# A two-block transformer on one core: the order of the delta-rule inverses, the keys and the top-k searches in the mixers

## Chip, cores, metric

One core of one Trainium2 chip runs the whole program in one launch. The metric is the device time in microseconds (us). The engines are TensorE (PE, with its weight loads PEld), VectorE (DVE), ScalarE (ACT), GpSimd (POOL) and the DMA queue that SyncE (SP) issues.

## What is computed

A first block of two layers (a banded attention and a SwiGLU; a forgetting attention and a mixture of experts) is followed by a second block of two layers, each a hybrid mixer and a gated MLP. Only the mixers are touched. A mixer takes T = 272 tokens (16 meta tokens and 256 real ones) and computes, cut to what matters:

```
q, k, v = silu(causal_conv4(proj))            # 4 heads of 128 each
q = l2norm(q) * 128**-0.5;  k = l2norm(k)
gated delta rule per chunk:                   # decay g, beta from projections
    m   = strict_lower(beta * (k k^T) * decay)
    u,w = solve(I + m, [beta v, beta exp(g) k])
    v'  = u - w S;   o = (q exp(g)) S + (q k^T decay) v'
    S   = S exp(g_last) + (k exp(g_last - g))^T v'
o_a = rms_norm(o) * silu(z)
sparse attention:
    score = sum_h relu(iq_h . ik) * iw_h      # 8 heads of 64
    keep the 64 best real keys of each query, and the 16 meta keys
    o_b = softmax(rope(rms(q)) . rope(rms(k))) v
y = sigmoid(gate_a) * (o_a @ w_a) + sigmoid(gate_b) * (o_b @ w_b);  out = y @ w_out
```

## The kernel before

**Weights.** All weight matrices pass in a fixed order, the list `plan`, through five ring buffers of 1 MB. Every piece (a chunk) of the mixer holds 256 columns for 1024 inputs. ScalarE copies it to a rounded half `wH` (`high`, L1215), VectorE subtracts that from it, which leaves `ringL` (`low`, L1780; a split), and TensorE takes three products of halves for every product. `take` on each engine does these cuts up to two chunks ahead. A chunk is two keys of 128 output features (`product`, L473), each 8 x 3 products of 128x128 by 128x272 into one PSUM bank.

**Strands.** A mixer's middle part is written as strands, Python generators which yield at the end of each turn. `weave` (L153) goes round them, one turn each, and so writes out one engine's instructions; every engine has its own copy of each strand, with the yields placed so that the turns of the engines match. Engines run their instructions in that order and wait on semaphores.

```
def weave(strands):
    while strands:
        strands = [x for x in strands if next(x, 0) is None]
...
weave([projections(), delta_a(), delta_b(), attention()])
```

`until(key)` makes a strand yield until another has put the key into `done`. The strands of before are:

- `projections` (L837, L1483, L2230): six chunks with a convolution (queries 0 and 1, keys 2 and 3, values 4 and 5), then kik, two qb, two iq, two zz, and after `until(("o", 2))` eight gate chunks. A chunk takes four turns.
- `delta_a` (L1046): the scalars; the norms of the 8 heads of queries and keys after chunk 3 (`normed`); then tile 0 (16 tokens) and after it tile 1 (128 tokens): inverse, values, advance.
- `delta_b` (L1054): tile 2 (128 tokens), inverse and values from the norms on; its advance after `("o", 1)`; then the norm of the outputs.
- `attention` (L1071, L2455): from the end of iq on, norm and rotation of the index key and queries; for each of two tiles, the index scores, then eight rounds of MAX8 and MATCH_REPLACE8; between the two tiles the norm and the rotation of qb and kb; then twelve units (4 heads x 3 tiles) of softmax attention.

**Inverse** (L903, L1571, L2315, L2610). I + M is inverted for the four heads of a tile side by side. The start is Gd, its sums `cum` and `kk` on TensorE, M and D by logarithm and exponential, M's transpose, and X and XT for blocks of two. Then each level doubles the block: GpSimd masks the transpose (CT), TensorE forms Y = CT x X, ScalarE copies it to Yb, TensorE forms dXT and dX, VectorE subtracts both. A tile of 128 has six such levels, tile 0 three. One level takes four turns.

**Values and advance.** Transposes of v and k, the products q k, u and w; then v' = u - wS, the output and the state S, which goes from tile to tile.

**PSUM.** Eight banks are given out in rotation (`Slots`, L103); `keep=True` holds one until `give`. A taker waits until what the bank held before is read.

Of the kernel before, what the change touches and what calls it, by code (L numbers as in the profile page):

```python
# [9 lines left out]
ALU = mybir.AluOpType  # L10
# [29 lines left out]
    ("lm", 896), ("lmt", 896), ("colsel", 15), ("inv1", 1), ("eps5", 1), ("eps6", 1),  # L40
# [118 lines left out]
def build(nc, a):  # L159
    ctx = ExitStack()  # L160
    with ctx:
# [20 lines left out]
        small_w = sb("small_w", [128, 96])  # L182
        base = (nc.sbuf_base + 31) // 32 * 32
# [53 lines left out]
        sc_ = Stage(sem, "delta_scalars")  # L237
        da = Stage(sem, "delta_a", "pe act dve pool")
# [13 lines left out]
        for s_ in (mem, start, rope, swa, att, mixo, ln, ffn, fox, router, dense, moe, rms, pj, sc_, da, db, ix, tail):  # L252
            every += s_.all
# [164 lines left out]
        score, work = ar.area(S), ar.area(S)  # L418
# [23 lines left out]
        mx8 = sm[:, 472:480]  # L442
# [6 lines left out]
        mix_of = {"a": (da, set_a), "b": (db, set_b)}  # L449

        def tensor_program(pe):
# [374 lines left out]
            def mixer(L):  # L826
# [10 lines left out]
                def projections():  # L837
# [4 lines left out]
                    for c in range(6):  # L842
                        yield from pair(c, "conv", pj.dve)
                        if c in (3, 5):
                            yield
                            done.add(("conv", c))
                    yield from pair(0, "kik", pj.act)
                    for c in range(2):
                        yield from pair(c, "qb", pj.act)
                    for c in range(2):  # L850
                        yield from pair(c, "iq", pj.act)
                    done.add("attention")
                    for c in range(2):
                        yield from pair(c, "zz", pj.act)
                    yield from until(("o", 2))
# [3 lines left out]
                def col_stats(steps, name, n, src):  # L859

                    bank = PB.take(pe, (name, L), (steps.act, (name, "root", L)), keep=True)
                    for i in range(n):
# [3 lines left out]
                        if i % 2:  # L866
# [5 lines left out]
                def spread(steps, name, n, i, end):  # L872
                    bank = PB.take(pe, (name, "spread", L, i), end)
                    pe.wait_ge(*steps.dve.at((name, "root", L)))
                    mm(bank[:, 0:T2], C("ident", i, 1, n).to_broadcast([n, 128]), roots.of((name, L))[0:n, :], True,
                       True).then_inc(*steps.pe.up((name, "spread", L, i)))
# [17 lines left out]
                def normed():  # L894
                    yield from until(("conv", 3))
                    yield from col_stats(sc_, "qk", 8, None)
                    for i in range(8):
                        spread(sc_, "qk", 8, i, (sc_.dve, ("qk normed", L, i)))
                        if i % 2:
                            yield  # L900
                    done.add("qk")

                def inverse(t, which):  # L903
                    st, (Gd, EG, Mm, DT, MT, X, XT, Yb, CT) = mix_of[which]
# [3 lines left out]
                    bank = PB.take(pe, ("cum", L, t), (st.act, ("EG", L, t)), keep=True)  # L908
# [8 lines left out]
                    pe.wait_ge(*sc_.dve.at(("qk normed", L, 7)))  # L917
# [18 lines left out]
                    levels = 7 if n == 128 else 4  # L936
                    for l in range(1, levels):
# [10 lines left out]
                        yield  # L948
# [6 lines left out]
                        if l < levels - 1:  # L955
                            bank = PB.take(pe, ("dX", L, t, l), (st.dve, ("X", L, t, l)), keep=True)
                            b5 = four(bank[:, :])
                            for h in range(4):
                                ins = mm(b5[0:n, h, 0:n], XT[0:n, h, 0:n], Yb[0:n, h, 0:n], h == 0, h == 3,
# [1895 lines left out]
```

## Time and profile before

| | us |
|---|---|
| median of 3 runs | 2624.61 (2621.23 to 2634.22) |
| the profiled execution, its own time | 2624.92 |
| its span in the trace | 2622.8 |
| PE, DVE, ACT, POOL busy | 2398.1, 1776.6, 1315.6, 40.6 |

The span runs from the first to the last instruction of the trace; some 2 us of the time lie around it. Busy time is the union of an engine's instructions. The granted clock is the TensorE clock as a share of 2.4 GHz, and has two levels, 1.2 and 2.4 GHz. A line of the trace has the start, the duration, the engine, the source line (often a helper: L455 is every matrix product but the transposes, which are L463), the operation and its tiles; x8 means eight in a row. A product of plain float32 leaves two records, one of rounded halves leaves one. Tile W stands for all big work buffers, rX, sq and kv for others in which the strands keep matrices.

### The profile page before, as it was taken

The page shows a single profiled execution, that of the slowest core. Times are in us where ns is not written, and L with a number is a line of the kernel's source. Part 1 is how long each engine was busy: PE and PEld are TensorE (multiplying, and loading weights), DVE is VectorE, ACT ScalarE, POOL GpSimd, SP SyncE. Part 2 cuts the span into 40 slices and gives each one's busy share as a digit, 9 for nine tenths or more (in the row PEclk, how much of TensorE's full clock was granted, in tenths as well). Part 3 has the DMA queues.
Part 4 walks back from the last instruction along what each step waited for, and adds up shares of the span by engine and source line. Part 5 has one row for each costly group of instructions (what it writes and reads, how often), then busy time and mean ns, then how long its engine had stood idle before and what let it go on. Part 6 is the DMA issues. An engine that isn't in the chain of part 4 may idle for free.

```text
span 2622.8 us, 35504 instructions
## 1 busy us (share of the span) xinstructions
PE 2398.1 (91%) x15008; PEld 2132.6 (81%) x15008; DVE 1776.6 (68%) x2425; ACT 1315.6 (50%) x1620; POOL 40.6 (2%) x50
## 2 busy tenths in 40 slices
PE   6989999868999999999996898799999898799999
PEld 6679989567888888888885887688999787688999
DVE  5755553747888898898896547655774557656773
ACT  4554443426777776776775433244443433243442
POOL 0000000000000000000000001000000001000000
PEclk9989999878999999999998888799999889799999
DMA  7225444026999999999994221034545221043544
GB/s 249 81 85 189 164 158 146 1 81 234 360 340 340 364 340 335 366 344 331 364 345 171 97 90 40 1 129 136 176 158 191 90 88 49 1 129 129 177 152 138
DMA packets 162373, 482.16 MB, mean 184 GB/s; under 512 B 8992, under 2 KB 102304, under 8 KB 130976
## 3 DMA queue, kind: packets, MB, share of 16 engines
q1 hardware_dynamic: 162208, 479.83, 51.8%
q8 instruction: 120, 1.97, 0.3%
q14 instruction: 45, 0.37, 0.0%
HBM read 478.75 MB, written 1.05 MB: 183 GB/s over the span
## 4 chain that ended last, share of the span: by engine, by line
PE 81%; DVE 11%; ACT 5%; issue 1%; SPq 1%; DMA 0%; DVEq 0%; ACTq 0%
PE pb L455 79%; ACT wH L1213 2%; PE pb L463 2%; DVE ringL L1759 2%; DVE W L1768 1%; DVE rX L1768 1%; DVE TM L1774 1%; DVE sq L1759 1%; ACT L1210 1%; DVE W L1759 0%; DVE W L2489 0%; DVE rX L1762 0%; DVE nL L1759 0%; DVE sm L1895 0%; ACT W L1210 0%
## 5 line engine op out<-in xcount | busy, mean ns | idle before, releaser
L1759 DVE TENSOR_TENSOR ringL<-ring,wH 128x2048 fp32r<-128x2048 f32 (+1 forms) x467 | 1036.7, 2222 | 458.3 <-ACT wH L1213 457.9
L1213 ACT ACTIVATE wH<-ring 128x2048 fp32r<-128x2048 f32 (+1 forms) x467 | 866.4, 1857 | 509.0 <-PE pb L455 483.0
L455 PE MATMUL pb<-nH,wH 128*128 128x272 f32 (+1 forms) x2056 | 617.2, 300 | 34.9 <-DVE nL L1759 34.9
L455 PE MATMUL pb<-nL,wH 128*128 128x272 f32 (+1 forms) x2056 | 602.4, 293 | 0.0
L455 PE MATMUL pb<-nH,ringL 128*128 128x272 f32 (+1 forms) x2056 | 602.2, 293 | 0.0
L455 PEld LDWEIGHTS pb<-nH,wH 128*128 128x128 f32 x2056 | 403.1, 196 | 46.3 <-issue 43.4
L455 PEld LDWEIGHTS pb<-nL,wH 128*128 128x128 f32 x2056 | 403.1, 196 | 1.1
L455 PEld LDWEIGHTS pb<-nH,ringL 128*128 128x128 f32 x2056 | 403.4, 196 | 0.0
L455 PE MATMUL pb<-wH,xgH 128*128 128x512 f32 x704 | 284.6, 404 | 4.8 <-DVE ringL L1759 4.8
L455 PE MATMUL pb<-wH,xgL 128*128 128x512 f32 x704 | 280.6, 399 | 0.0
L455 PE MATMUL pb<-ringL,xgH 128*128 128x512 f32 x704 | 278.2, 395 | 0.0
L455 PEld LDWEIGHTS pb<-wH,xgH 128*128 128x128 f32 x704 | 132.7, 189 | 35.6 <-issue 4.8
L455 PEld LDWEIGHTS pb<-wH,xgL 128*128 128x128 f32 x704 | 132.3, 188 | 31.1
L455 PEld LDWEIGHTS pb<-ringL,xgH 128*128 128x128 f32 x704 | 132.9, 189 | 30.1
L455 PE MATMUL pb<-hL,wH 128*128 128x272 f32 (+1 forms) x528 | 150.9, 286 | 0.0
L455 PE MATMUL pb<-hH,ringL 128*128 128x272 f32 (+1 forms) x528 | 150.8, 286 | 0.0
L455 PE MATMUL pb<-hH,wH 128*128 128x272 f32 (+1 forms) x528 | 150.8, 286 | 0.0
L455 PE MATMUL pb<-wH,hgH 128*128 128x512 f32 x352 | 112.6, 401 | 0.0
L455 PE MATMUL pb<-W 128*128 128x128 f32 (+3 forms) x576 | 104.8, 328 | 6.3 <-ACT W L1213 5.8
L455 PE MATMUL pb<-ringL,hgH 128*128 128x512 f32 x352 | 110.2, 394 | 0.0
L455 PE MATMUL pb<-wH,hgL 128*128 128x512 f32 x352 | 110.0, 393 | 0.0
L1213 ACT ACTIVATE W<-pb 128x256 f32<-128x256 f32 (+4 forms) x108 | 39.5, 381 | 122.9 <-PE pb L455 96.3
(241 smaller groups left out, 3311.3 us busy)
## 6 DMA issues: line engine op xcount, KB each, us to landing
ring<-w_exp_in SPq DMA_DIRECT2D x176, 1024.0 KB, 4.9
ring<-w_exp_out SPq DMA_DIRECT2D x88, 1024.0 KB, 5.0
ring<-w_up SPq DMA_DIRECT2D x44, 1024.0 KB, 4.8
ring<-w_in SPq DMA_DIRECT2D x28, 1024.0 KB, 5.1
ring<-w_ffn_in SPq DMA_DIRECT2D x22, 1024.0 KB, 4.8
ring<-w_down SPq DMA_DIRECT2D x32, 704.0 KB, 4.0
ring<-w_out SPq DMA_DIRECT2D x16, 1024.0 KB, 5.4
ring<-w_gate SPq DMA_DIRECT2D x16, 1024.0 KB, 5.4
```

The lines of the kernel that those rows point to most:

```text
L455: return pe.e.matmul(out, lhsT, rhs, start=start, stop=stop, **kw)
L463: return pe.e.transpose(out, in_, C("ident", 0, n, n))
L1210: return act.e.activation(out, x, func, **kw)
L1213: return act.e.activation(out, x, ACT.Copy, **kw)
L1759: return dve.e.tensor_tensor(out, x, y, op)
L1768: return dve.e.scalar_tensor_tensor(out=out, in0=x, scalar=s, in1=y, op0=o1, op1=o2)
L1774: return dve.e.reciprocal(out, x)
```

## The change

The strands become `delta(0)`, `delta(1)`, `delta(2)`, `norms`, `queries`, `attention` and `projections`, in this order within a turn. Tile 0 gets semaphores (`dm`) and small buffers of its own; 768 columns of constants that nothing reads are taken out of the pack and the buffer `extra` of the same size is added. The three inverses start together when the keys are normed, tile 2 one turn later. A level takes two turns. The key chunks come first, the queries next, with norms of their own. `iq` comes before `qb`. The values of tiles 1 and 2 start after tile 0's output; the state is formed ahead of the output. The norm and rotation of qb and kb is a strand of its own beside the searches; both tiles' scores come first and the two searches alternate step by step. Rotations come two to a turn. Tile 0's dX shares a PSUM bank with its dXT, and its EG, kb, w and qe, which are not used, are left out.

```diff
-    ("lm", 896), ("lmt", 896), ...
+    ("lm", 128), ("lmt", 896), ...
-            for c in (8, 0, 1, 2, 3, 4, 5, 13, 9, 10, 11, 12, 6, 7):
+            for c in (8, 2, 3, 0, 1, 4, 5, 13, 11, 12, 9, 10, 6, 7):
-        score, work = ar.area(S), ar.area(S)
+        score, work = [ar.area(S), extra[:, 256:512]], [ar.area(S), extra[:, 512:768]]
...
# TensorE, projections
-                    for c in range(6):
+                    for c, part in ((2, 0), (3, "k"), (0, 0), (1, "q"), (4, 0), (5, "v")):
                         yield from pair(c, "conv", pj.dve)
-                        if c in (3, 5):
+                        if part:
                             yield
-                            done.add(("conv", c))
+                            done.add(("conv", part))
                     yield from pair(0, "kik", pj.act)
                     for c in range(2):
+                        yield from pair(c, "iq", pj.act)
+                    done.add("iq")
+                    for c in range(2):
                         yield from pair(c, "qb", pj.act)
-                    for c in range(2):
-                        yield from pair(c, "iq", pj.act)
-                    done.add("attention")
+                    done.add("qb")
...
+                def norms():
+                    for part, first in (("k", 4), ("q", 0)):
+                        yield from until(("conv", part))
+                        yield from col_stats(sc_, part, 4, lambda i: (sc_.dve, (part + " normed", L, i)))
+                        done.add(part)
...
# TensorE, a level of the inverse: two yields taken out
                         ins.then_inc(*st.pe.up(("Y", L, t, l)))
                         yield
                         PB.give(("Y", L, t, l))
-                        yield
                         bank = PB.take(pe, ("dXT", L, t, l), (st.dve, ("XT", L, t, l)), keep=True)
...
+                            if t:
+                                bank = PB.take(pe, ("dX", L, t, l), (st.dve, ("X", L, t, l)), keep=True)
+                                b5 = four(bank[:, :])
+                            else:
+                                b5 = b4[:, :, 64:128]
...
                         PB.give(("dXT", L, t, l))
-                        yield
...
+                def delta(t):
+                    if t == 0:
+                        yield from scalars()
+                    yield from until("k")
+                    if t == 2:
                         yield
+                    yield from inverse(t)
+                    if t:
+                        yield from until(("o", 0))
+                    yield from values(t)
+                    if t:
+                        yield from until(("o", t - 1))
+                    yield from advance(t)
+                    if t == 2:
+                        yield from col_stats(db, "o", 4, lambda i: (db.dve, ("o normed", L, i)))
...
# ScalarE, start of the inverse: exp of M ahead of the wait for DT
+                    act.wait_ge(*st.dve.at(("log M", L, t)))
+                    f(Mm[0:n, :, 0:n], Mm[0:n, :, 0:n], ACT.Exp, scale=-1.0).then_inc(*st.act.up(("exp M", L, t)))
                     act.wait_ge(*st.dve.at(("DT", L, t)))
...
# VectorE, attention: both searches
+                    for r in range(8):
+                        nxt = work if r % 2 else keep
                         dve.wait_ge(*ix.dve.last())
+                        for z in range(2):
+                            dve.e.max(mx8[z], cur[z]).then_inc(*ix.dve.up())
                         dve.wait_ge(*ix.dve.last())
+                        for z in range(2):
+                            dve.e.match_replace(nxt[z], mx8[z], cur[z], -3e38).then_inc(*ix.dve.up())
+                        cur = nxt
+                        yield
...
-                weave([projections(), delta_a(), delta_b(), attention()])
+                weave([delta(0), delta(1), delta(2), norms(), queries(), attention(), projections()])
```

## Rows read from the trace of the kernel before

**Rows 1.** The page: its span and busy times with shares.
```profile
span 2622.8 us, 35504 instructions
...
PE 2398.1 (91%) x15008; PEld 2132.6 (81%) x15008; DVE 1776.6 (68%) x2425; ACT 1315.6 (50%) x1620; POOL 40.6 (2%) x50
```
**Rows 2.** Busy times by stretch: us, PE, PEld, DVE, ACT, POOL, clock, DMA share, GB/s.
```profile
1453.00:1760.00 307.00, 268.88 (x1788) 239.71 (x1786) 190.07 (x409) 114.81 (x198) 14.05 (x15) 0.86 0.23 72
2050.00:2354.00 304.00, 262.18 (x1793) 234.91 (x1791) 190.31 (x409) 115.63 (x199) 14.05 (x15) 0.89 0.23 73
...
1540.00:1570.00 30.00, 30.00 (x287) 28.90 (x286) 12.07 (x14) 9.51 (x15) 3.90 (x5) 1.00 0.35 106
...
1600.00:1660.00 60.00, 43.19 (x256) 35.34 (x252) 49.18 (x125) 16.90 (x37) 6.55 (x6) 0.82 0.03 10
1660.00:1690.00 30.00, 25.82 (x125) 21.87 (x126) 17.12 (x50) 7.77 (x22) 0.00 (x0) 0.67 0.00 1
```
**Rows 3.** The chain of waits from 1600 to 1660 us, shares by line.
```profile
by line: DVE sq L1759 12.7%; DVE W L1768 11.7%; DVE W L1759 11.7%; PE pb L455 10.9%; DVE W L2489 10.7%; DVE sm L2487 8.7%; DVE W L1762 6.4%; issue 4.8%; ACT L1210 4.3%; DVE TM L1759 3.5%; DVE TM L1774 3.1%; ACT rX L1210 2.7%; ACT TM L1210 1
```
**Rows 4.** VectorE in order of time: two splits among the gates.
```profile
1743.04 2.29 DVE L1759 TENSOR_TENSOR ringL<-ring,wH 128x2048 fp32r<-128x2048 f32 x1 [1.51 <-ACT wH L1213]
...
1749.06 2.29 DVE L1759 TENSOR_TENSOR ringL<-ring,wH 128x2048 fp32r<-128x2048 f32 x1 [1.51 <-ACT wH L1213]
```
**Rows 5.** TensorE in order of time: dXT and dX of a level of tile 2.
```profile
1555.62 2.05 PE L455 MATMUL pb<-W 128*128 128x128 f32 x16
```
**Rows 6.** VectorE in order of time: the subtractions of two successive levels of tile 2.
```profile
1547.83 1.28 DVE L1759 TENSOR_TENSOR W<-W,pb 128x512 f32<-128x512 f32 x2 [1.64 <-PE pb L455]
...
1557.71 1.28 DVE L1759 TENSOR_TENSOR W<-W,pb 128x512 f32<-128x512 f32 x2 [1.64 <-PE pb L455]
```
**Rows 7.** ScalarE and VectorE in order of time: table load and reciprocal of the norms.
```profile
1499.98 1.28 ACT L1210 ACT_TABLE_LOAD   x1
...
1502.21 1.83 DVE L1774 RECIPROCAL TM<-TM 8x272 f32<-8x272 f32 x1
```
**Rows 8.** VectorE groups of 1453 to 1760: busy us (overlaps once), mean ns, idle us before.
```profile
L1768 DVE SCALAR_TENSOR_TENSOR W<-pb,sm,pk 128x128 f32<-128x128 f32 x8 | 2.2, 342 | 0.2 <-PE pb L455 0.2
...
L1759 DVE TENSOR_TENSOR sq<-pk,sq 128x512 f32<-128x512 f32 x2 | 1.4, 691 | 0.1
```
**Rows 9.** VectorE in order of time: convolution of the third and fourth key.
```profile
1469.69 3.03 DVE L1768 SCALAR_TENSOR_TENSOR W<-pb,pk,W 128x271 f32<-128x271 f32 x6
```
**Rows 10.** VectorE groups from 1600 to 1690: busy us, mean ns, idle us before.
```profile
L1768 DVE SCALAR_TENSOR_TENSOR W<-TM,sm,W 128x256 f32<-128x256 f32 x14 | 7.6, 540 | 0.4
L2487 DVE MAX8 sm<-W 128x8 f32<-128x256 f32 x16 | 6.8, 424 | 0.3
L2489 DVE MATCH_REPLACE8 W<-sm,W 128x256 f32<-128x256 f32 x16 | 6.5, 408 | 0.0
...
L2489 DVE MATCH_VALUE_LOAD W<-sm,W 128x8 f32 x16 | 1.5, 92 | 0.5
```
**Rows 11.** VectorE in order of time: the last two steps of a rotation.
```profile
1645.80 0.43 DVE L1759 TENSOR_TENSOR W<-W,pk 128x272 f32<-128x272 f32 x1
1646.26 0.44 DVE L1759 TENSOR_TENSOR W<-W,TM 128x272 f32<-128x272 f32 x1
```
**Rows 12.** TensorE in order of time: products and transposes of attention units.
```profile
1701.08 0.50 PE L463 MATMUL pb<-pk,W 128*16 128x128 f32 x3
1701.51 1.12 PE L455 MATMUL pb<-W,TM 16*128 16x128 f32 x6
1702.47 0.62 PE L455 MATMUL pb<-W 128*128 128x272 f32 x2
```
**Rows 13.** DMA issues: the pack, KB, median us to landing.
```profile
pk<-pack SPq DMA_DIRECT2D x1, 3127.5 KB, 17.0
```
**Rows 14.** GpSimd and VectorE in order of time: a mask and a rotation step beside it.
```profile
1643.54 1.09 POOL L2620 TENSOR_TENSOR kv<-sq,pk 128x512 f32<-128x512 f32 x1 [4.98 <-PE pb L455]
1643.75 1.18 DVE L1759 TENSOR_TENSOR W<-W,pk 128x272 f32<-128x272 f32 x1
```

More of the change, by code:

```diff
@@ L892, in scalars, with inverse @@
                     yield
[L894 to L904, printed above, removed]
+                def norms():
[3 more added lines that the diff above has]
+                        done.add(part)
+                def inverse(t):
+                    st, (Gd, EG, Mm, DT, MT, X, XT, Yb, CT) = delta_of[t], inverse_of[t]
                     t0, t1 = tiles[t]
@@ new lines, in turned2, with queries @@
+                def turned2(name, src, rot):
+                    bank = PB.take(pe, ("turned", L, name), (ix.dve, ("turned", L, name)), keep=True)
+                    mm(bank[:, 0:T2], C(rot), src, True, True).then_inc(*ix.pe.up(("turned", L, name)))
+                def queries():
+                    yield from until("qb")
+                    yield from col_stats(ix, "qb", 5, lambda i: (ix.dve, ("qb normed", L, i)))
+                    yield
+                    pe.wait_ge(*ix.dve.at(("qb normed", L, 4)))
+                    for names in ((0, 1), (2, 3), (4,)):
+                        for i in names:
+                            turned2(("qb", i), qb[:, i, :] if i < 4 else kb_, "rota")
+                        yield
+                        for i in names:
+                            PB.give(("turned", L, ("qb", i)))
+                    done.add("queries")
@@ L1560, in scalars, with norms, inverse @@
                     yield
[L1562 to L1572 removed]
+                def norms():
+                    for part, first in (("k", 4), ("q", 0)):
+                        yield from until(("conv", part))
+                        yield from col_stats(sc_, part, 4, lambda i: qkv[:, first + i, :], 1.0,
+                                             lambda i: pj.act.at(("conv silu", L, first + i)))
+                        done.add(part)
+                def inverse(t):
+                    st, (Gd, EG, Mm, DT, MT, X, XT, Yb, CT) = delta_of[t], inverse_of[t]
                     n = tiles[t][1] - tiles[t][0]
@@ L1638, in attention, with queries @@
+                def queries():
+                    yield from until("qb")
+                    yield from col_stats(ix, "qb", 5, lambda i: qb[:, i, :] if i < 4 else kb_, 1.0 / 128,
+                                         lambda i: pj.act.at(("qb", L, i) if i < 4 else ("kik", L, 0)))
+                    for i in range(4):
+                        yield
+                    done.add("queries")
                 def attention():
-                    yield from until("attention")
+                    yield from until("iq")
@@ L2280, in col_stats @@
                     yield
+                    for i in range(n):
+                        dve.wait_ge(*steps.pe.at((name, "spread", L, i)))
+                        x, s, step = scaled(i)
+                        stt(x, x, s, PB.of((name, "spread", L, i))[:, 0:T2], ALU.mult, ALU.mult).then_inc(
+                            *steps.dve.up(step))
                 def scalars():
@@ L2492, in attention @@
[L2492 to L2508 removed]
+                    dve.wait_ge(*ix.dve.last())
@@ L2509, in attention @@
+                    dve.wait_ge(*ix.dve.last())
+                    for z in range(2):
+                        tt(keep[z], cur[z], score[z], ALU.is_equal).then_inc(*ix.dve.up())
+                    dve.wait_ge(*ix.dve.last())
+                    for z in range(2):
+                        ts(keep[z], keep[z], -BIG, ALU.mult).then_inc(*ix.dve.up(("mask", L, z + 1)))
+                    yield from until("queries")
                     n_u = len(units)
```

496 lines of the change are left out of this document (219 added, 277 removed).

## The prediction

> **What bounds the kernel now.** I read the page's totals first, then the chain of waits, then busy times by stretch, then single stretches in order of time. By the totals TensorE is busy 91% and VectorE 68% [rows 1], but these average over stages with different limits. The change touches only the two mixers, so the question is what each mixer's woven part is bound by. It lasts 307 us in the first layer and 304 in the second, with the same picture [rows 2]. Inside it TensorE is busy 269 us at a mean granted clock of 0.86, so its work at full clock is about 269 x 0.86 = 231 us; some 75 us are idle time and time at the 1.2 GHz level. They are not spread evenly. While projections and the inverse of tile 2 run together (1540 to 1570) TensorE is busy all the time at 2.4 GHz. From 1600 to 1690 no projection is left that may run: the gate products wait for ("o", 2), and the inverse of tile 1, the top-k searches and the advances are chains that go from engine to engine. There TensorE is 69 of 90 us busy at granted clocks of 0.82 and 0.67, hardly any weights arrive, and VectorE is 49 of 60 us busy [rows 2]; the chain of that stretch gives TensorE 10.9% and most of the rest to VectorE lines [rows 3]. From 1720 on the gates run alone at TensorE's full pace, a split every 6.02 us [rows 4].
>
> **The change, step by step, in turns.** One turn is one round of the strands. At full clock a chunk of projections takes 6.02 us (the distance of two splits, [rows 4]) in four turns, 1.5 us of TensorE a turn. A 128-wide inverse level has 8 products for dXT and dX, which leave 16 records in 2.05 us [rows 5], and 4 for Y, half of that: say 3.0. Check: with one inverse of 128 and the small one a level takes 9.87 us in four turns [rows 6]; less 6.0 and 3.0 that leaves 0.9 for the small one, whose 16-column products are short. Both are sums of work and not of waits, as TensorE is full there, so this beat can be taken over.
>
> Counting yields in the new order: keys are convolved by turn 9, their norms are done in turn 12, the three inverses start in turn 13, their levels run in turns 19 to 31, all advances end by turn 40, the output norm by turn 42. Attention starts in turn 40, scores in 46 to 49, the eight top-k rounds in 49 to 56, its twelve units from 57 to about 70. Projections before the gates end with turn 55, and the gates go straight on, turns 56 to 87. So ("o", 2) no longer holds anything up, and the gates cover the units. Each stretch then costs what its busiest engine has to do, plus chains that nothing covers:
>
> (a) to turn 9, two chunks and the scalars, from 1453 to the end of the fourth key's convolution at 1472.7 [rows 9]: 19.5 us, as now.
> (b) key norms, turns 9 to 12: a bare chain of Silu, four squares, column sums, a table load of 1.28, the root, a reciprocal of 1.83 [rows 7], spreads and four scalings: about 11.5 us, against 8 of TensorE work.
> (c) turns 13 to 18: VectorE builds M, DT, X, XT of three tiles. Per 128-tile 2.2 for the eight steps of the two logarithms, half of that each for M's four and Gd's four, and four steps of 0.69 for X and XT [rows 8]: 7 each, 3 for the small tile, 17 in all, and three convolutions of 1.5 (six steps in 3.03, [rows 9]) and a split of 2.3 [rows 4]. Tile 2's last pieces fall behind the first Y. 21 us (15 if the chains overlap better, 28 if every piece stands ahead of Y).
> (d) turns 19 to 31: TensorE 18 for projections, 2 x 17 for two inverses of six levels (the last without dX), 2 for the small one, 4 for the query norms, 2 for tile 0's values: 60 us. VectorE has some 39 of work here and is hidden. Five or six PSUM banks are held at once and the four spreads take four more, so I add 3 for banks not yet free (bounds 0 and 15, the latter one 1.2 us wait in each turn). 63.
> (e) turns 32 to 39: 12 for projections, 17 for transposes, qk, u, w, wS, dS and o: 29, with one hop 30.
> (f) turns 40 to 58: VectorE sets the pace: 16 score steps of 0.54, 9; 16 MAX8 of 0.42 and 16 replacements of 0.41 with value loads of 0.09, 15 [rows 10]; ten rotations of 1.3 (three steps of 0.44, two of them in [rows 11]), 13; three reciprocals of 1.8, 5; norm scalings 4; output scaling and gating 3; four splits and part of a fifth, 10: 59 in all, and 7 of waiting at its start and before the scores. 66. TensorE has 48 here. The alternation of the searches has no row; from below it is worth nothing, as VectorE idles only 0.8 us ahead of the present 48 steps [rows 10], and from above 32 x 0.07 = 2 us, if the steps overlap like the eight in [rows 8], whose 8 x 0.342 fit into 2.2. The 59 us hold it at nothing.
> (g) turns 59 to 87: 7.25 chunks, 44 us, and twelve units; one unit of a large tile is 0.50 + 1.12 + 0.62 of TensorE less overlap, 2.0 [rows 12]: 8 x 2.0, and less than 1 each for the small ones, 18 together: 62, and 4 for a start at the low clock level, as the gates have today. 66.
>
> Sum: 19.5 + 11.5 + 21 + 63 + 30 + 66 + 66 = 277 against 307, 30 less per layer. TensorE's total in it, 231, agrees with the total of the window, so nothing was dropped. The ends of (c), (d) and (f) taken together make it 250 to 296 (f down to 48 if VectorE's queue of searches and rotations ran beside TensorE instead of ahead of it).
>
> The chunks keep their size of 1 MB and only their order in the DMA queue changes; it has been idle for most of 1600 to 1690 and gets the same pieces earlier, so no transfer is late that was not. What stands behind a late operand is new: the inverse strands come before the projections on every engine, so a late Y holds up the projection behind it, then its evacuation and the next split. In (d) TensorE has 3.4 us of other work between a tile's dX and its next Y, against 1.3 of VectorE's subtractions [rows 6], which is why I take no stall there; without that cover each level would cost about 1.5.
>
> The pack shrinks by 768 columns of 128 x 4 bytes, 384 KB, of 3127.5 [rows 13]. It stands ahead of the third chunk in the queue and at 17.0 us for 3.1 MB is worth at most 2 us; other transfers share the time, so I take 1.4. GpSimd's masks stay 15 per layer. A VectorE subtraction of the same shapes that met a mask took 1.18 us instead of 0.43 [rows 14]. Today some such meetings lie where VectorE is the limit; after the change nearly all lie in (d), where TensorE's 60 us hide them, and I cost them at nothing. Without that cover they would be at most 15 x 0.75 = 11 us a layer; in (c), at the first masks, two or three could cost 2 us. The Trainium skill, "SBUF — State Buffer", section "Who interferes with whom", says that a VectorE instruction with two SBUF inputs and a GpSimd instruction that reads SBUF shut each other out for the whole instruction; by that rule, denser VectorE work meets more masks, which speaks against the change, and the trace agrees with the rule.
>
> Result: 2624.9 (the profiled execution, 0.3 over the median of the runs) - 2 x 30 - 1.4 = 2563.5 us.
>
> **Rivals.** *More.* VectorE's stretch (f) folds into TensorE's, 18 less a layer: 2624.9 - 96 - 1.4 = 2527. For it: waits of VectorE for TensorE are short today; against: each engine keeps its written order, and units wait for masks that stand behind rotations. *Given back.* The three inverses run at a granted clock as between 1600 and 1660, 0.82, and hops add up: (d) and (e), 93 us, become 113, and (c) goes to its upper end of 28: 27 of the 30 are gone, 2617.5. *Slower.* TensorE makes short stops between products because a bank or an operand is one hop late, its clock stays at the mean of 1660 to 1690, 0.67, through (d) and (e): 93 / 0.67 = 139, 46 more per layer, 16 more net: 2624.9 + 32 - 1.4 = 2655. It decides from a clock below 93 / (93 + 30) = 0.76. For it: that stretch had just such stops; against: with projections mixed in the clock was 1.00 [rows 2]. The Trainium skill, "TensorE: Matmul & The Clock Gate", section "A second HAM failure mode: psum-queue depth-cycling", tells of a kernel whose clock swung between its levels because it stopped briefly at each PSUM bank; that is this rival's mechanism, and 1540 to 1570, with rotating banks at 1.00, does not bear it out. *Not what it says.* If the advances still ended after the projections, the gates would go on waiting and only the alternation would be left, under 1%; I count it in "given back".
>
> **Chances and range.** Forecast 0.68, more 0.16, given back 0.09, slower 0.07. A measurement of this kernel can tell about 0.5%, 13 us, from no change. "Given back" reaches beyond that by 0.02, so faster 0.86, same 0.07, slower 0.07. The bounds of the costs, 250 to 296 a layer, would be 2510 to 2602; both at their ends at once is unlikely below, so 2520 to 2605.
>
> **What would show it.** Each mixer's woven part 277 us, not 307; gate splits 6.0 to 14 us apart straight after z, no stretch without weights landing; levels of tiles 1 and 2 beating at 9.6 us per two turns with TensorE full at clock 1.00; VectorE nearly full in the searches. It would be wrong if TensorE's clock fell below 0.8 in the levels, if it waited on banks, or if the norm of the keys stood longer than 15 us alone.

## The result and the profile after

Before 2625.4 us (median of 6 runs), after 2611.0 us (6 runs, 2608.5 to 2613.3): ratio 0.9948, interval 0.9934 to 0.9961. The change is faster, as forecast, but by 14 us where 61 were forecast, and 2611.0 lies above the range that ended at 2605. In the runs below a ratio is to the kernel before on the same chip; differences of two ratios are turned into us with 2625. The intervals of the ratios reach 4 to 8 us to either side, so differences of some 5 us between two versions are not told apart, and where two intervals overlap the text says so.

The page after answers to [rows 1]. TensorE's busy time fell by 24 us and the span by only 13, so TensorE now idles more:

```profile
span 2609.9 us, 35512 instructions
...
PE 2374.0 (91%) x15008; PEld 2115.3 (81%) x15008; DVE 1775.9 (68%) x2417; ACT 1320.6 (51%) x1622; POOL 45.3 (2%) x50
```

Next, busy times by stretch (columns as in [rows 2]) for each mixer whole, from the normed input to the last gate. The kernel before:

```profile
1437.50:1759.60 322.10, 281.85 (x1878) 252.71 (x1878) 198.25 (x420) 119.89 (x200) 14.05 (x15) 0.86 0.22 69
...
2037.50:2353.00 315.50, 274.28 (x1878) 247.03 (x1878) 193.17 (x416) 116.60 (x198) 14.05 (x15) 0.89 0.22 71
```

The changed kernel:

```profile
1437.50:1751.00 313.50, 266.46 (x1878) 242.25 (x1878) 197.85 (x416) 122.24 (x202) 16.56 (x15) 0.90 0.22 71
...
2028.00:2341.00 313.00, 267.50 (x1878) 242.31 (x1878) 192.75 (x412) 118.45 (x199) 16.29 (x15) 0.90 0.22 71
```

Busy time times clock is TensorE's work at full clock. The rest of the busy time is what the low clock cost, and the rest of the stretch is idle time (us; the clock is rounded, so within 3):

| | length | work at full clock | lost to clock | idle |
|---|---|---|---|---|
| before, first / second mixer | 322 / 315.5 | 242 / 244 | 39 / 30 | 40 / 41 |
| after | 313.5 / 313 | 240 / 241 | 27 / 27 | 47 / 45.5 |

The work is the same within the rounding. The gain of the first mixer, 9 us, is that of the clock (12.8), while idle time grew by 7; in the second, 2.5 us, the same pattern is seen (3.5 of the clock, 4 more idle), but it is hardly larger than the rounding. The second mixer had lost less to the clock before, so it had less to give. The forecast had counted on both kinds of loss shrinking: of the 76 us between the work (231) and the stretch from 1453 to 1760, it left 46, and 67 were measured.

Now the seven stretches (a) to (g), first mixer, after; their ends are VectorE's and TensorE's instructions that end each stage:

```profile
1453.00:1475.00 22.00, 15.57 (x99) 15.10 (x97) 11.21 (x21) 9.79 (x16) 0.00 (x0) 0.84 0.35 114
1475.00:1487.00 12.00, 9.72 (x47) 6.47 (x48) 7.78 (x13) 5.46 (x9) 0.00 (x0) 0.86 0.06 18
1487.00:1512.00 25.00, 17.16 (x136) 15.97 (x134) 20.65 (x65) 18.11 (x26) 1.38 (x2) 0.86 0.26 85
1512.00:1574.00 62.00, 57.92 (x482) 53.54 (x483) 36.40 (x59) 19.23 (x34) 15.17 (x13) 0.94 0.11 35
1574.00:1608.00 34.00, 31.61 (x264) 30.98 (x262) 20.73 (x46) 10.12 (x13) 0.00 (x0) 1.00 0.29 94
1608.00:1676.00 68.00, 53.10 (x310) 44.12 (x310) 55.23 (x124) 26.12 (x47) 0.00 (x0) 0.90 0.20 62
1676.00:1751.00 75.00, 68.30 (x452) 62.95 (x452) 37.88 (x81) 26.60 (x52) 0.00 (x0) 0.89 0.30 99
1453.00:1751.00 298.00, 253.39 (x1785) 229.14 (x1783) 189.89 (x404) 115.42 (x193) 16.56 (x15) 0.91 0.23 73
```

The inverses (62 us, TensorE 93% busy) are as hoped. Stretch (f), the searches, has VectorE's 55 us in it and TensorE idle for 15. The end of (f), TensorE and VectorE in order of time:

```profile
1664.73 1.28 PE L462 MATMUL pb<-W 128*128 128x272 f32 x2 [5.32 <-DVE W L1764]
...
1666.03 0.43 PE L462 MATMUL pb<-nL,wH 128*128 128x272 f32 x1
...
1669.28 0.29 PE L462 MATMUL pb<-nL,wH 128*128 128x272 f32 x1
...
1676.52 0.81 PE L470 MATMUL pb<-pk,W 128*16 128x128 f32 x3 [5.69 <-DVE W L1767]
```

```profile
1640.00:1676.00 36.00, 23.92 (x148) 21.37 (x144) 34.20 (x89) 11.05 (x17) 0.00 (x0) 0.90 0.19 59
```

TensorE stands 5.32 us for a query's rotation (L1764) and 5.69 us for the first unit's scaling (L1767), while VectorE is busy 34.2 of 36 us. In the first pause VectorE works through rotations and a step of both searches (1661.7 to 1663.4), which stand ahead of the operand in its written order. In the second the last search step is over at 1669.8, and a split of 2.28 us, a gating of 1.29 us, the masks and the unit's own steps come ahead of the operand. After each pause a product takes 0.43 us instead of 0.29, the 1.2 GHz level, and the second such spell reaches almost 10 us into (g).

### The profile page after: what moved, and what is told of

Read it like the earlier page. It is cut to its first block, busy times and chain, and to the rows that moved or that the text cites. A ratio compares the mean times of both kernels' runs of the same rounds, so it can differ in the third digit from the quotient of the medians.

```text
span 2609.9 us, 35512 instructions
## 1 busy us (share of the span) xinstructions
PE 2374.0 (91%) x15008; PEld 2115.3 (81%) x15008; DVE 1775.9 (68%) x2417; ACT 1320.6 (51%) x1622; POOL 45.3 (2%) x50
## 4 chain that ended last, share of the span: by engine, by line
PE 80%; DVE 13%; ACT 4%; issue 2%; DMA 1%; SPq 1%; DVEq 0%; ACTq 0%
PE pb L462 78%; DVE ringL L1764 3%; PE pb L470 2%; ACT wH L1226 2%; DVE rX L1773 1%; DVE W L1773 1%; DVE TM L1779 1%; DVE W L1764 1%; DVE nL L1764 0%; DVE sm L2508 0%; DVE sm L1900 0%; DVE sq L1764 0%; DVE W L2511 0%; ACT L1223 0%; ACT rX L1223 0%
## 5 line engine op out<-in xcount | busy, mean ns | idle before, releaser
L1764 DVE TENSOR_TENSOR ringL<-ring,wH 128x2048 fp32r<-128x2048 f32 (+1 forms) x467 | 1038.3, 2226 | 437.6 <-ACT wH L1226 437.3
L462 PE MATMUL pb<-nH,wH 128*128 128x272 f32 (+1 forms) x2056 | 623.7, 303 | 34.9 <-DVE nL L1764 34.9
L1226 ACT ACTIVATE W<-pb 16x128 f32<-16x128 f32 (+4 forms) x110 | 40.9, 387 | 135.0 <-PE pb L462 118.6
```

The source lines that it names most:

```text
L462: return pe.e.matmul(out, lhsT, rhs, start=start, stop=stop, **kw)
L1226: return act.e.activation(out, x, ACT.Copy, **kw)
L1764: return dve.e.tensor_tensor(out, x, y, op)
```

## The experiments

**Is VectorE's queue of searches on the path?** Same edit in both kernels:

```
 for r in range(8):
+    if r > 1:
+        yield
+        continue
     nxt = work if r % 2 else keep
```

> The changed kernel, with 2 of the 8 rounds of both top-k searches on VectorE; the turns stay, so this leaves out part of the search and nothing else. Theory A (VectorE's written order paces the stretch before the units, and TensorE's pause and its time at the low clock at the start of the units come from it): 6 rounds x 1.7 us is 10 us of VectorE a layer; the stretch ends 8 to 10 us earlier in each layer and the 8 us at granted clock 0.50 behind it shrink as well, 2611 - 20 = 2591 us (2583 to 2595). Rival B (turns and TensorE's own work set the pace, searches lie beside them): the searches are covered, 2607 to 2611 us.

Measured: 2596.8 us, ratio 0.9896 (0.9873 to 0.9919), 14 us below the changed kernel. That is between A's and B's numbers and nearer to A's (its range ended at 2595): 20 us of VectorE are worth 14.

> The kernel before, with 2 of the 8 rounds of each top-k search (part of the search is left out, turns stay): 12 rounds x about 0.95 us, 11 us of VectorE a layer. Theory A: its 1600 to 1690 was bound by chains from engine to engine as well, and the searches of tile 1 stand in VectorE's order among the subtractions of the inverse, so it gains too, about as much as the changed kernel: 2625 - 18 = 2607 us (2601 to 2612). Rival B: VectorE is not what ends the waits there, the hops of the inverse are: 2620 to 2625 us.

Measured: 2613.4 us, ratio 0.9960 (0.9945 to 0.9976), 10.5 us. That too is between the two, 1 us above A's range. So the searches are on the path in both kernels; whether by more in the changed one (14 us against 10.5) the intervals do not tell.

**The alternation undone.**

```
-for r in range(8):            # both tiles in each round
+for z in range(2):
+    cur = score
+    for r in range(8):        # one tile; 16 turns on every engine
```

> The changed kernel, with the two searches one behind the other again (16 turns of one round instead of 8 turns of two; the same 32 instructions). Theory A: VectorE's work is the same but for 32 x 0.07 us; the same work in twice the turns lets projections run beside it, so 2611 us within 6. Rival C (the alternation carries most of the gain of the change): 2611 + 10, 2621 us or more.

Measured: 2603.9 us, ratio 0.9922 (0.9905 to 0.9939), 7 us *faster* than the changed kernel, just beyond A's bound of 6, though the two intervals overlap slightly (0.9934 is the lower end of the changed kernel's). C is refuted. On VectorE the alternation does what it was priced at. One step pair, VectorE in order of time, changed kernel and then one behind the other (this pair from the version called "best" below):

```profile
1649.32 0.75 DVE L2508 MAX8 sm<-W 128x8 f32<-128x256 f32 x2
...
1651.02 0.43 DVE L2508 MAX8 sm<-W 128x8 f32<-128x256 f32 x1
```

```profile
1640.79 0.43 DVE L2513 MAX8 sm<-W 128x8 f32<-128x256 f32 x1
...
1641.77 0.43 DVE L2513 MAX8 sm<-W 128x8 f32<-128x256 f32 x1
```

Two rounds take 1.70 us instead of 2 x 0.98: 0.26 saved, 2.1 us a layer. But a turn then holds 1.7 us of search instead of 1.0, and TensorE gets only its 1.5 us of projection in it. TensorE with 16 turns, and its waits for scalings from 1437 to 1760 (us in total, times, longest):

```profile
1640.00:1676.00 36.00, 36.00 (x240) 33.61 (x237) 33.55 (x76) 14.30 (x17) 0.00 (x0) 0.91 0.37 117
1676.00:1700.00 24.00, 13.80 (x81) 11.94 (x80) 16.94 (x42) 6.52 (x19) 0.00 (x0) 0.79 0.15 45
```

```profile
PE pb L470 <- DVE W L1767: 15.0, 4, 8.8
```

It is busy 36.00 of 36 us against 23.92 in the changed kernel, but then 13.80 of 24 against 22.82. Most of what the searches' stretch gains is a pause moved behind it, where the longest wait for a scaling is now 8.8 us instead of 5.7; 3 us of TensorE's busy time in this mixer are gained by 1700.

**The queries' norm and rotations behind the searches.**

```
 def queries():
-    yield from until("qb")
+    yield from until("searched")
```

> The changed kernel, with the norm and the rotations of the attention's queries started only behind the searches, instead of beside them. Theory A: VectorE's 10 to 12 us of them leave the stretch of the searches and stand alone with the first gates ahead of the units; gates run beside them, which TensorE needs, but the units come later and nothing covers their small hops: 2611 us within 6. Rival F (VectorE's whole sum decides, wherever it stands): 2611 us within 2.

Measured: 2598.7 us, ratio 0.9891 (0.9865 to 0.9917), 15 us faster, outside A's 6 and F's 2. Moving 12 us of VectorE from the stretch where VectorE is full to one where gates run is worth more than any other single edit by the medians; the intervals of the edits overlap.

**kik and iq early**, beside the inverses. The order of the weights is shown; the projections of every engine change alike.

```
-for c in (8, 2, 3, 0, 1, 4, 5, 13, 11, 12, 9, 10, 6, 7):
+for c in (8, 2, 3, 13, 11, 12, 0, 1, 4, 5, 9, 10, 6, 7):
```

> The changed kernel, with chunks 13, 11 and 12 (kik and iq) brought in and multiplied right after the keys, so that rotations, scores and searches of the sparse attention fall beside the inverses, where VectorE is busy 36 of 62 us. Theory A: some 30 us of VectorE leave the 68 us stretch, which becomes TensorE's 50, and the inverse stretch grows by at most 10: 5 to 15 us a layer, 2611 - 20 = 2591 us (2581 to 2601). Rival B: a late subtraction costs TensorE there as much as it saves later, since a search round of 1.7 us stands ahead of each turn's next subtraction: 2605 to 2617 us.

Measured: 2604.3 us, ratio 0.9916 (0.9899 to 0.9932), 8 us faster: between A's numbers and B's, nearer to B's.

> The changed kernel, with both edits that came out faster: kik and iq right behind the keys, and the two searches one behind the other. Theory A: they act on the same stretch, and with one round of 0.95 us of VectorE a turn beside the inverses the subtractions are held up half as long: 3 to 6 us a layer below the one with the early chunks alone, 2604 - 9 = 2595 us. Rival B: once the searches lie beside the inverses, where they stand in a turn decides nothing more: 2604 us within 4.

Measured: 2596.9 us, ratio 0.9886 (0.9862 to 0.9910). The serial searches are worth another 8 us by the ratios (7 by the medians), and the number is within A's; the intervals overlap.

**Projections ahead in every turn.**

```
-weave([delta(0), delta(1), delta(2), norms(), queries(), attention(), projections()])
+weave([projections(), delta(0), delta(1), delta(2), norms(), queries(), attention()])
```

> The changed kernel, with the projections ahead of all other strands in every engine's turn, as before the change, instead of behind them. Theory A: ScalarE's and VectorE's copies, convolutions and splits come in time, the second split of a layer comes 2 us earlier again, and TensorE has a product in front while it waits for a chain: 2 to 4 us a layer, 2611 - 6 = 2605 us. Rival E: in the inverse stretch the order within a turn that repeats does not matter, and what projections gain the chains lose: 2611 us within 4.

Measured: 2602.6 us, ratio 0.9907 (0.9881 to 0.9932), 11 us faster (8 by the medians); A's direction, somewhat more. One place is seen at the start of the layer: a split of VectorE waits for ScalarE's copy, which in the changed kernel stands behind the scalars' table loads. The changed kernel, then this one:

```profile
1454.75 2.29 DVE L1764 TENSOR_TENSOR ringL<-ring,wH 128x2048 fp32r<-128x2048 f32 x1 [3.85 <-ACT wH L1226]
```

```profile
1453.32 2.29 DVE L1764 TENSOR_TENSOR ringL<-ring,wH 128x2048 fp32r<-128x2048 f32 x1 [1.64 <-ACT wH L1226]
```

The execution in this trace took 2611.9 us, the longest of the four and as long as the changed kernel's 2612.1, and its first mixer is as long as there. So the trace shows the place, and not that the gain of the medians comes from it.

**Keys first undone.** The order of the weights and the other engines' projections change alike.

```
-for c, part in ((2, 0), (3, "k"), (0, 0), (1, "q"), (4, 0), (5, "v")):
+for c, part in ((0, 0), (1, "q"), (2, 0), (3, "k"), (4, 0), (5, "v")):
```

> The changed kernel, with the two query chunks ahead of the two key chunks again, and the norms in the same order, so that the three inverses start only when queries and keys are both convolved (about 8 turns later); all else as changed. Theory A (keys first lets TensorE's products of q and v run beside the inverses, and this is a real part of the gain): the 12 us of projections that then stand ahead were the cover of a part of the inverse stretch, but the key norms have fewer of their waits bare; 3 to 6 us a layer slower, 2611 + 8 = 2619 us. Rival D (TensorE has to do the same products, and the bare chain of the norms costs as much in either place): 2611 us within 4.

Measured: 2606.5 us, ratio 0.9923 (0.9898 to 0.9949): 7 us faster by the ratios and 4.5 by the medians, with overlapping intervals, so it is not told from D's "within 4". A's 8 us loss is refuted.

**Tile 0 apart.** Tile 0's inverse, values and advance come first, and GpSimd's masks likewise; tiles 1 and 2 still run in the same turns. This is not the old order, in which tile 2's inverse ran beside tile 0's and tile 1's came last:

```
 yield from until("k")
+if t:
+    yield from until(("o", 0))
 if t == 2:
     yield
 yield from inverse(t)
-if t:
-    yield from until(("o", 0))
```

> The changed kernel, with tile 0's inverse, values and advance ahead of the inverses of tiles 1 and 2, which still run in the same turns; all else as changed. Theory A (three inverses in the same turns carry the gain, since they end while projections are left to cover TensorE): tile 0 alone takes its 4 levels and its advance, some 15 turns, the large inverses start that much later and their advances come when the projections have run out: 8 to 15 us a layer slower, 2611 + 24 = 2635 us. Rival D (TensorE's sum of work is the same and only the place of its pauses moves): 2611 us within 6.

Measured: 2628.9 us, ratio 1.0035 (1.0019 to 1.0051), 23 us slower than the changed kernel by the ratios (18 by the medians) and slower than before: theory A. Without tile 0's inverse beside the other two nothing of the gain is left. What three inverses in the same turns bring over the old order, and what levels of two turns bring instead of four, no run separates. TensorE from 1512, where the changed kernel has 57.92 of 62 (above):

```profile
1512.00:1574.00 62.00, 47.38 (x368) 44.71 (x368) 35.67 (x74) 24.33 (x35) 8.29 (x5) 0.91 0.27 85
...
1640.00:1676.00 36.00, 22.62 (x128) 19.85 (x129) 26.48 (x82) 8.21 (x14) 0.00 (x0) 0.78 0.10 30
```

**Combinations.** Three versions follow: queries late and serial searches; the early chunks, serial searches and projections ahead; and the first pair with projections ahead, called "best" from here:

> The changed kernel, with the queries' norm and rotations behind the searches and the searches one behind the other: the two edits of the attention that came out faster, 14 and 7 us. Theory G (in the changed kernel VectorE's turns are longer than TensorE's in the stretch of the searches, and each edit spreads the same VectorE work over more turns): they act on the same 36 us of VectorE and add up in part, 2611 - 18 = 2593 us (2588 to 2597). Rival H (once spread, more turns only put the units later): 2599 us or more.

Measured: 2592.4 us, ratio 0.9876 (0.9852 to 0.9900).

> The changed kernel, with kik and iq early, the searches one behind the other, and the projections ahead of all other strands in every turn. Theory G: the projections' place acts on the key norms' stretch and on the end, the two others on the searches, so they add up: 2597 - 9 = 2588 us (2583 to 2592). Rival I: with the searches beside the inverses, projections ahead delay the chains, which now carry more: 2597 us or more.

Measured: 2590.6 us, ratio 0.9873 (0.9853 to 0.9892), at the upper end of G's range.

> The changed kernel, with queries behind the searches, the searches one behind the other, and the projections ahead in every turn. Theory G: 2593 - 8 = 2585 us (2580 to 2591). Rival H: 2594 us or more.

Measured: 2583.6 us, ratio 0.9852 (0.9828 to 0.9876). G's numbers held in all three; gains that act on the same stretch add up in part.

**What holds "best"?** Three runs on it, the first with the two-round edit from above, the second with all four edits, the third with keys first undone.

> The version with queries behind the searches, searches one behind the other and projections ahead in every turn (2583.6 us), with 2 of the 8 rounds of each search; turns stay, part of the search is left out. Theory G (its gain comes from taking VectorE off the path in the searches): the same 12 rounds that were worth 14 us in the changed kernel are now mostly covered by TensorE, 0 to 6 us, 2578 to 2584 us. Rival J (the searches are on the path there as before and the gain came from elsewhere): again 12 us or more, 2572 us or less.

Measured: 2571.6 us, ratio 0.9792 (0.9772 to 0.9813), 12 us below by the medians, 16 by the ratios, for 24 us less of VectorE: rival J. Spreading the searches did not take them off the path. My theory G was right on the edits and wrong on the reason.

> All four edits on the changed kernel: kik and iq right behind the keys, searches one behind the other, queries behind the searches, projections ahead in every turn. Theory G: once VectorE's work of the searches is spread over twice the turns, moving it beside the inverses brings little more, as it was worth 4 us on top of the serial searches (2597 against 2604 with another order), and the queries' part then stands where attention would otherwise begin its units: 2584 us within 6. Rival K (early chunks add their 8 us): 2577 us or less.

Measured: 2592.0 us, ratio 0.9870 (0.9848 to 0.9891), 8 us above "best" by the medians and 5 by the ratios, whose intervals overlap: beyond G's bound by the median, and K's further gain is refuted. That the fourth edit costs time is not shown; that it brings none is. Its windows suggest why. TensorE right after the inverses, and VectorE's last unit and the first gate that then runs alone:

```profile
1574.00:1608.00 34.00, 26.67 (x167) 23.76 (x168) 26.67 (x65) 11.03 (x14) 0.00 (x0) 0.80 0.26 77
```

```profile
1701.78 0.17 DVE L1791 COPY mX<-pb 128x16 f32<-128x16 f32 x1 [0.26 <-PE pb L462]
...
1706.53 0.50 DVE L1782 TENSOR_SCALAR W<-pb,pk 128x272 f32<-128x272 f32 x1 [4.16 <-PE pb L462]
```

The attention now ends at 1702, 29 us earlier than in "best" (1731), but the gates still end at 1736 (1737 in "best"). They wait for ("o", 2), and TensorE is busy only 27 of the 34 us from 1574 to 1608, at clock 0.80. My reading, which no run tried by itself, is that two things hold a layer: the attention's chain (rotations, scores, searches, queries, units, 1610 to 1731 in "best", with the last gate 6 us behind) and TensorE's work that may not start before ("o", 2). Shorten one and the other remains.

> The 2583.6 us version with the query chunks ahead of the key chunks again. Theory L (keys first brings nothing: the norms' chain stands as bare in either place, and the changed kernel without it was 6 us faster): 2578 us within 5. Rival A (keys first was only spoiled by VectorE's queue in the searches, where the early end of the inverses put the gates behind them): 2588 us or more.

Measured: 2579.8 us, ratio 0.9814 (0.9786 to 0.9843), 4 us below "best" by the medians and 10 by the ratios, with overlapping intervals: within L's numbers, and A is refuted. With the run above, keys first brings nothing in either version and may cost 4 to 10 us. The busy times of its first mixer and two of TensorE's waits from 1437 to 1760 (us in total, times, longest), then the same two of the changed kernel:

```profile
1437.50:1731.50 294.00, 262.57 (x1877) 238.51 (x1878) 194.84 (x412) 118.44 (x199) 16.63 (x15) 0.92 0.24 76
```

```profile
PE pb L470 <- DVE W L1771: 4.7, 3, 2.9
...
PE pb L462 <- DVE W L1768: 1.7, 1, 1.7
```

```profile
PE pb L470 <- DVE W L1767: 11.2, 4, 5.7
...
PE pb L462 <- DVE W L1764: 7.7, 2, 5.3
```

L1771 and L1768 answer to L1767 and L1764: TensorE's waits for scalings fell from 11.2 to 4.7 us, those for rotations and subtractions from 7.7 to 1.7. The work is again 262.57 x 0.92 = 242; the clock costs 21 and idle time is 31, 52 together where the changed kernel has 74.

**Half-way, and the inverses once more.** kik and iq ahead of the values' chunks only, in both orders of keys and queries; and tile 0 first in the version just above.

> The 2583.6 us version with kik and iq behind keys and queries but ahead of the values' chunks, so that the sparse attention's chain starts 8 turns earlier while enough projections are left beside the inverses. Theory M (its length is set by one chain, rotations, scores, searches, queries, units, from 1610 to 1731, in which VectorE waits little, and TensorE has spare time beside it): 8 turns of the inverse stretch are some 18 us of head start, of which tile 0's values, which wait for the v chunks, and VectorE's double work beside the inverses take back a half: 2583 - 10 = 2573 us (2566 to 2580). Rival N (TensorE then runs out of other work while the gates wait for tile 2's output, as in the version with these chunks right behind the keys, where it was busy 22 of 34 us from 1574): 2581 us or more.

Measured: 2607.5 us, ratio 0.9941 (0.9919 to 0.9964), 23 us slower than "best": N's side, and far beyond it; M is refuted.

> The same with the query chunks ahead of the key chunks (2579.8 us without the earlier kik and iq). Theory M: 2580 - 10 = 2570 us (2562 to 2576). Rival N: 2578 us or more.

Measured: 2578.6 us, ratio 0.9835 (0.9806 to 0.9864): no difference from 2579.8 that the intervals tell, as N has it. TensorE from 1574 to 1608, first the former, then this one:

```profile
1574.00:1608.00 34.00, 24.56 (x174) 21.32 (x174) 29.22 (x61) 13.62 (x28) 0.00 (x0) 0.91 0.20 63
```

```profile
1574.00:1608.00 34.00, 32.74 (x271) 30.16 (x271) 29.80 (x79) 13.17 (x26) 1.09 (x1) 1.00 0.20 63
```

With keys first the inverses end before the v chunks are convolved, and all advances wait; with keys last they do not. That reading fits the windows and the order of turns, but no run tried it alone.

> The 2579.8 us version with tile 0's inverse, values and advance ahead of the inverses of tiles 1 and 2. Theory A (three inverses in the same turns are the part that gains, whatever the attention does): 2580 + 18 = 2598 us (2592 to 2604), as it cost 18 to 20 in the changed kernel. Rival O (that price came from the gates, which wait for tile 2's output, and is hidden where the attention's chain ends last): 2580 to 2588 us.

Measured: 2602.1 us, ratio 0.9921 (0.9893 to 0.9949), 22 us slower by the medians: theory A again, with the other edits out of the way, and O is refuted.

## Why the prediction was off

**Right.** The direction; the work of TensorE, which stays (forecast 231 us from 1453 on, measured 253.4 x 0.91 = 231); and that the inverses side by side are a real part of the change: with tile 0 apart it loses 23 us by the ratios, and the best version 22 by the medians (28 by the ratios). Stretch (f) came as forecast: 66 us with 48 of TensorE's work in it, measured 68 with 53.10 x 0.90 = 48; VectorE's work there was priced at 59 and measured at 55. The alternation was bounded by 0 and 2 us and saved 2.1 of VectorE.

**Right by luck.** The inverse stretch (d) took 62 us against 63. But the forecast had 60 of work and 3 of waiting in it, and measured were 57.92 x 0.94 = 54 of work, 3.5 lost to the clock and 4 idle.

**The terms that were mis-sized**, forecast and measured, first mixer: (a) 19.5, 22; (b) 11.5, 12; (c) 21, 25; (e) 30, 34; (f) 66, 68; (g) 66, 75. With (d) they sum to 298 where 277 was forecast, so 9 of 30 us came. The bounds, 250 to 296, were made from (c), (d) and (f) alone; (a), (e) and (g), which had none, ran over by 15.5 of the 21 us. The pack was priced at 1.4 us and gave 0.1 at the start of the first mixer (1437.5 us in both traces).

In (g) the work was 68.30 x 0.89 = 61 as forecast (62), and 14 us of low clock and idle time stand where I had 4. TensorE from 1676 to 1686 and from 1700 to 1731, and the longer of its two waits in the latter:

```profile
1676.00:1686.00 10.00, 9.48 (x37) 8.36 (x38) 5.04 (x15) 2.83 (x11) 0.00 (x0) 0.50 0.32 106
...
1700.00:1731.00 31.00, 26.10 (x174) 23.86 (x173) 13.95 (x35) 9.16 (x21) 0.00 (x0) 0.89 0.28 93
```

```profile
1719.14 0.18 PE L470 MATMUL pb<-pk,W 16*16 16x16 f32 x1 [3.29 <-DVE W L1767]
```

The "4 for a start at the low clock level" was good: 9.48 us at half clock cost 4.7. What failed is "the gates cover the units", for which nothing was put. From 1700 to 1731 TensorE is idle for 4.9 us, nearly all of it in two waits for a unit's scaling (3.3 and 1.5 us), and loses 2.9 to the clock; short idle pieces ahead of 1700 and behind 1731 make up the rest.

In (e) TensorE's work was 31.6 where I had 29, which may be work that (d) left over. In (a) the failed step is "19.5 us, as now": I kept the rows of before, though the scalars' table loads now come ahead of the weights' copy (1.4 us at one split, above). In (c) the cause stays open: TensorE waited 4.2 us there for one VectorE result; a meeting of a GpSimd mask with a VectorE step, priced at up to 2 us, is seen once and cost 0.75 (below).

**The step that failed behind them** is the rule "each stretch then costs what its busiest engine has to do", plus chains that nothing covers. It took units and gates, and projections and advances, as covering one another wherever both were in the same turns. In the traces TensorE stops for single operands that stand late in VectorE's written order, and low clock follows the longer stops; together these left 67 us beside the work where I had 46. By the same rule I took the new order of keys, the alternation and the queries' strand beside the searches as neutral or helpful. Undone one at a time, they are worth about 7 us (keys, overlapping intervals), 7 (searches, slightly overlapping) and 15 (queries), projections in their old place 11, and all four together 35 by the ratios, 0.9948 against 0.9814 (31 by the medians).

**The rivals.** *Given back*, 2617.5, came closest in time, but not by its mechanism: (d) and (e) took 96 us at clocks of 0.94 and 1.00, not 113 at 0.82. Its nearness is luck: most of the loss lay in (g), (c) and (a). *More* was on the wrong side: VectorE's stretch does not fold into TensorE's. *Not what it says* did not occur either: the advances ended before the projections. *Slower* did not occur; the clock in the inverses was 0.94, and the key norms stood 12 us and not 15. The clock swings that the Trainium skill, "TensorE: Matmul & The Clock Gate", section "A second HAM failure mode: psum-queue depth-cycling", tells of are thus not seen in (d) and (e), with banks rotating at 0.94 and 1.00.

**Open.** How the gain divides between inverses side by side and levels of two turns instead of four. What the wait for ("o", 2) costs: the gates lie in the memory of tile 2's inverse, so the wait could not be taken away alone, and it wasn't tried. Why kik and iq half-way cost 23 us with keys first and nothing with keys last is argued, not shown. The best version measured is 2579 to 2580 us, 17 short of the forecast.

## What to carry to other kernels

Split a stretch into work at full clock, clock loss and idle time before pricing a change of order: here the first stayed at 240 to 244 us in every mixer split this way, and the gains and losses were in the other two. When strands share turns across in-order engines, a step saved on one engine can be worth less than nothing if it makes the turn longer than the other engine's share in it: here 2 us a layer were saved on VectorE, and without that saving the kernel was 7 us faster. Bounds belong on every stretch of a sum, above all on one whose engines are said to cover each other. Parts of one change should be undone one at a time even when the whole is faster: moving tile 0 out of the common turns cost 23 us, and undoing four other parts gave 35.

## What the runs showed of the hardware

TensorE's clock in the changed kernel was at the 1.2 GHz level for the next 4 us of products after a pause of 5.3 us, and for 9 us after one of 5.7 us (rows above; products of 0.43 us until 1685.8). From 1574 to 1608, with 2.4 us idle in short pieces, it stayed at 1.00.

VectorE steps that meet a GpSimd mask take longer, and so do the masks. GpSimd, then VectorE, in order of time at the end of (c) and the start of (d) of the changed kernel:

```profile
1508.91 1.09 POOL L2632 TENSOR_TENSOR kv<-sq,pk 128x512 f32<-128x512 f32 x1
1512.03 1.17 POOL L2632 TENSOR_TENSOR W<-W,pk 128x512 f32<-128x512 f32 x1 [2.03 <-ACT W L1226]
1513.17 0.75 POOL L2632 TENSOR_TENSOR extra<-sq,pk 16x64 f32<-16x64 f32 x1
1513.88 1.08 POOL L2632 TENSOR_TENSOR kv<-sq,pk 128x512 f32<-128x512 f32 x1
```

```profile
1509.12 0.96 DVE L1764 TENSOR_TENSOR extra<-sq,pk 16x64 f32<-16x64 f32 x1
1510.11 0.21 DVE L1764 TENSOR_TENSOR extra<-pk,extra 16x64 f32<-16x64 f32 x1
...
1512.29 1.47 DVE L1764 TENSOR_TENSOR W<-pk,W 128x512 f32<-128x512 f32 x1
1513.68 3.44 DVE L1764 TENSOR_TENSOR ringL<-ring,wH 128x2048 fp32r<-128x2048 f32 x1
...
1517.75 0.69 DVE L1764 TENSOR_TENSOR W<-pk,W 128x512 f32<-128x512 f32 x1
```

A 16 x 64 step took 0.96 us instead of 0.21 beside the mask from 1508.91, a 128 x 512 step 1.47 instead of 0.69 beside the one from 1512.03, and the split 3.44 instead of 2.29 beside the one from 1513.88: 2.7 us of VectorE in all, of which only the first 0.75 lie in (c). A 16 x 64 mask took 0.75 us here and 0.29 alone (at 1508.51). TensorE was busy all the time from 1512 to 1518, so the later meetings held up nothing of it there.

Two dependent search steps back to back cost 0.98 us a round, and 0.85 when the other tile's steps stand between them.
